# One core, f32: norms of the third block applied after the projection that follows them, the gated linear layer in another order, the expert gate moved

**Profiler page.** The page is one execution under the profiler, slowest core; times in us unless marked ns, Lnnn a source line. Parts: engine busy times, 40 slices in busy tenths (PEclk is TensorE's granted clock), DMA queues, the critical chain, the costliest instruction groups (busy, mean ns, idle before and its releaser), DMA issues.

```text
span 2509.7 us, 30195 instructions
## 1 busy us (share of the span) xinstructions
PE 2049.2 (82%) x12607; PEld 1211.2 (48%) x12607; DVE 586.2 (23%) x1650; ACT 322.7 (13%) x784; POOL 122.8 (5%) x164
## 2 busy tenths in 40 slices
PE   7999999897555666798765656669899999979999
PEld 3444547564222222485322322234578744547874
DVE  1223335822000000223000000033524302332330
ACT  1023311221000000102000000011411101201110
POOL 0100003600000000000000000011000000000000
PEclk9999999589888778899978787879899999969999
DMA  9876763017999999953999999984044335303430
GB/s 356 325 262 228 277 209 137 31 59 305 425 426 426 426 427 426 323 191 120 424 425 427 426 426 425 426 308 154 31 134 157 145 105 181 101 18 125 160 118 17
DMA packets 190494, 634.46 MB, mean 253 GB/s; under 512 B 7393, under 2 KB 89457, under 8 KB 157640
## 3 DMA queue, kind: packets, MB, share of 16 engines
q1 hardware_dynamic: 186000, 623.84, 64.1%
q0 software_dynamic: 1472, 5.76, 0.6%
q10 hardware_dynamic: 2936, 3.66, 0.4%
HBM read 632.14 MB, written 1.09 MB: 252 GB/s over the span
## 4 chain that ended last, share of the span: by engine, by line
PE 62%; DMA 30%; DVE 5%; ACT 1%; issue 1%; POOL 1%; SPq 0%; POOLq 0%; DVEq 0%; ACTq 0%
DMA ring<-in_moe_w_down 30%; PE bank L573 18%; PE bank L588 16%; PE bank L2126 6%; PE bank L1788 4%; PE bank L669 2%; PE bank L901 2%; PE bank L632 2%; PE bank L859 2%; PE bank L660 2%; PE bank L497 1%; PE bank L1772 1%; PE bank L1805 1%; DVE arena L1339 1%; PE bank L1149 1%
## 5 line engine op out<-in xcount | busy, mean ns | idle before, releaser
L1772 PE MATMUL bank<-ring,arena 128*32 128x256 f32 x4096 | 316.3, 465 | 198.9 <-DMA ring<-in_moe_w_up 122.0
L588 PE MATMUL bank<-hT,ring 128*128 128x256 f32 x1920 | 423.2, 384 | 4.3 <-DVE arena L2167 3.0
L588 PEld LDWEIGHTS bank<-hT,ring 128*128 128x128 f32 x1920 | 369.8, 193 | 57.5 <-issue 6.1
L573 PE MATMUL bank<-ring,hT 128*128 128x512 f32 (+3 forms) x864 | 356.1, 571 | 7.9 <-DVE hT L523 3.5
L1772 PEld LDWEIGHTS bank<-ring,arena 128*32 128x32 f32 x4096 | 143.7, 128 | 357.5 <-DMA ring<-in_moe_w_up 158.8
L573 PEld LDWEIGHTS bank<-ring,hT 128*128 128x128 f32 x864 | 161.6, 192 | 191.7 <-issue 188.7
L1788 PE MATMUL bank<-ring,arena 128*32 128x256 f32 x2048 | 168.7, 488 | 83.0 <-DMA ring<-in_moe_w_down 73.7
L1788 PEld LDWEIGHTS bank<-ring,arena 128*32 128x32 f32 x2048 | 76.4, 134 | 162.2 <-DMA ring<-in_moe_w_down 80.6
L2126 PE MATMUL bank<-ring,arena 128*128 128x512 f32 x352 | 151.4, 592 | 0.0
L1628 DVE TENSOR_TENSOR arena<-arena,bank 128x256 f32<-128x256 f32 x32 | 13.5, 421 | 513.2 <-ACT arena L1688 513.2
L2126 PEld LDWEIGHTS bank<-ring,arena 128*128 128x128 f32 x352 | 66.9, 190 | 83.3 <-issue 83.2
(11 more groups left out here) (319 smaller groups left out, 1682.6 us busy)
## 6 DMA issues: line engine op xcount, KB each, us to landing
ring<-in_moe_w_gate SPq DMA_DIRECT2D x64, 2048.0 KB, 26.7
ring<-in_moe_w_up SPq DMA_DIRECT2D x64, 2048.0 KB, 26.1
ring<-in_moe_w_down SPq DMA_DIRECT2D x64, 2048.0 KB, 26.1
ring<-in_ada_w SPq DMA_DIRECT2D x24, 2048.0 KB, 13.0
ring<-in_w_up SPq DMA_DIRECT2D x44, 1024.0 KB, 7.5
ring<-in_w_in SPq DMA_DIRECT2D x11, 2048.0 KB, 13.3
ring<-in_w_down SPq DMA_DIRECT2D x10, 2048.0 KB, 7.9
ring<-in_w_out SPq DMA_DIRECT2D x6, 2048.0 KB, 7.9
```

The costliest lines, as they stand in the source:

```text
L573: ins = t_.matmul(bank[b][:, 0:n], lhsT(k)[:, P * t:P * t + P], w[:, k, c0:c0 + n], start=(k == 0), stop=(k == kt - 1))
L588: ins = t_.matmul(bank[b][:, 256 * (j % 2):256 * (j % 2) + 256], w[:, k, P * j:P * j + P], rhs[:, k, :], start=(k == 0), stop=(k == 7), sk ...
L1772: ins = t_.matmul(bank[4][32 * j:32 * j + 32, at:at + 256], xs_now[b][:, 4 * (c % 2) + k, :], w[:, k, 256 * j:256 * j + 256], start=(c % 2 ...
```

**Old kernel.**

| what | value |
|---|---|
| median of 3 runs | 2510.86 us (2505.34 to 2511.07) |
| profiled execution: time, span | 2511.8 us, 2509.7 us |
| PE busy over the span | 2049.2 us (82%) |
| VectorE, ScalarE busy | 586.2 us, 322.7 us |
| mean granted TensorE clock | 0.891 |
| chain that ended last | PE 62%, DMA 30%, DVE 5%, ACT 1% |
| DMA share, 640 to 1070 us (first expert layer) | 1.01 |
| DMA share, 1150 to 1600 us (second expert layer) | 0.94 |
| DMA share, 1690 to 2510 us | 0.22 to 0.42, by stretch |
| up projection, layer 1 of the third block | 154.76 us for 11 steps |
| evictions and convolution of a step, mean of one | ACT 0.597 us x2; DVE 0.408 us x4 and 0.477 us x8 |
| memory attention, layer 0 (output norm beside it) | 1781.85 to 1800.58 us |
| memory attention, layer 1 (nothing beside it) | 2184.65 to 2199.81 us |

**Task.**

```python
# second block, end of each of its two layers, then its last norm
h = h + m[:, :, 5] * ec_moe(modulate(rms_norm_2(h, norm2_g[i]), m[:, :, 3], m[:, :, 4]), *moe)
...
return rms_norm_2(h, final_g)

# third block
def rms_norm_3(x, g):
    y = xf * lax.rsqrt(jnp.mean(xf * xf, axis=-1, keepdims=True) + EPS)
    return (y * g.astype(jnp.float32)).astype(x.dtype)

for i in range(DEPTH_3):
    h = rms_norm_3(x, attn_norm[i])
    if i % N_MIXERS == 0:
        proj = h @ w_in_diff[j]      # q, k, v (768 each), mem_q (256)
        mix = diff_attention(...)
    else:
        proj = h @ w_in_gla[j]       # q, k (384 each), v, r (768 each), gate_low (16), mem_q (256)
        mix = gla_attention(q, k, v, r, gate_low, ...)
    cross = memory_cross_attention(mem_q, mem, mem_norm[i], w_mem_kv[i], mem_qk_norm[i])
    x = x + jnp.concatenate([mix, cross], axis=-1) @ w_out[i]
    h = rms_norm_3(x, ffn_norm[i])
    x = x + conv_ffn(h, w_up[i], conv_w[i], conv_b[i], w_down[i])

def gla_attention(...):
    log_a = jax.nn.log_sigmoid(gate_low @ gate_w + gate_b) / GLA_GATE_TAU
    ...                              # scores in chunks of 64, states between chunks
    o = rms_norm_3(o, out_norm_g)
    return o * jax.nn.silu(r)

def conv_ffn(h, w_up, conv_w, conv_b, w_down):
    u = h @ w_up                     # then a depthwise convolution of width 3 over tokens -> c
    a, g = jnp.split(c, 2, axis=-1)
    return (jax.nn.silu(g) * a) @ w_down
```

**Patch.** Four things are changed. (1) The experts' gate is applied by VectorE to each expert's 128 x 256 output inside the loop, where ScalarE copied it; the end of the layer then only adds, in the order `SUMS = (2, 3, 0, 1)`. (2) In the third block TensorE turns x itself; the gain goes in at the eviction, and the reciprocal root per token at the eviction of the projection that follows: by ScalarE and VectorE as a scale per partition for the attention projections, by VectorE as a row along the tokens for the up projection, whose evictions move from ScalarE to VectorE. The second block's last norm and the third's first are combined this way. The turns stand inside the projection ahead or behind. `HALVES = ((0, 0), (1, 0), (0, 1), (1, 1))` is the order of (half, tile) in the last down chunk. (3) In the gated linear layer the pieces come as 0, 1, 2, 4, with the 16 gate columns from a small load of their own (`gla_low_pe`); r's piece (3) is projected between the steps of the linear attention, the norm of the memory queries stands there too, and the memory attention comes last, with the output norm in parts beside it. (4) The output is stored in two halves.

```diff
-ORDER3 = ((4, 0, 1, 2, 3), (4, 5, 0, 1, 3, 2))
+ORDER3 = ((4, 0, 1, 2, 3), (0, 1, 2, 4, 3))
...
+        def squares_act(tag, ready):
+
+            a = nc.scalar
+            waits(a, *ready)
+            a.activation(flat_p, x[:, 0, :], ACT.Square, accum_out=stats[:, 0:1]).then_inc(*act_s.signals(f"{tag}.ss0"))
...
+        def squares_dve(tag):
+            v = nc.vector
+            v.wait_ge(*dve_s.latest())
+            v.tensor_tensor_reduce(out=flat_s, in0=x[:, 1, :], in1=x[:, 1, :], scale=1.0, scalar=0.0, op0=ALU.mult, op1=ALU.add,
+                                   accum_out=stats[:, 1:2]).then_inc(*dve_s.signals(f"{tag}.ss"))
...
+        def raw_turn_pe(tag, i, b, tiles, before, by):
+
+
+            claim(b)
+            waits(nc.tensor, *before)
+            for n, (t, k) in enumerate(tiles):
+                ins = nc.tensor.transpose(bank[b][:, P * n:P * n + P], x[:, t, P * k:P * k + P], ident)
+            ins.then_inc(*pe_s.signals(f"{tag}.T{i}"))
+            lend(b, (by, f"{tag}.e{i}"))
...
+        def raw_pair_act(tag, i, b, k, dst, gain):
+
+            nc.scalar.wait_ge(*pe_s.after(f"{tag}.T{i}"))
+            for n in range(2):
+                nc.scalar.activation(dst[:, k + n, :], bank[b][:, 2 * P * n:2 * P * n + 2 * P], ACT.Copy, scale=gain[:, k + n:k + n + 1])\
+                    .then_inc(*act_s.signals(*([f"{tag}.e{i}"] if n else [])))
...
+        def raw_four_dve(tag, i, b, t, k, dst, gain):
+
+            nc.vector.wait_ge(*pe_s.after(f"{tag}.T{i}"))
+            nc.vector.tensor_tensor(dst[:, k:k + 4, P * t:P * t + P], bank[b][:, :].rearrange("p (k s) -> p k s", s=P),
+                                    gain[:, k:k + 4].unsqueeze(2).to_broadcast([P, 4, P]), ALU.mult).then_inc(*dve_s.signals(f"{tag}.e{i}"))
...
+                if scale is not None:
+                    ins = nc.scalar.activation(d, src, ACT.Copy, scale=scale(t)) if t == 0 else nc.vector.tensor_scalar(d, src, scale(t), None, ALU.mult)
+                else:
+                    ins = nc.scalar.activation(d, src, ACT.Copy) if t == 0 else nc.vector.tensor_copy(d, src)
...
                 stage(2 * i + (2 + b), b)
+                v.wait_ge(moe_used, 12 * i + (96 * l + 6 * b + 6))
+                v.tensor_tensor(ys[b], bank[6][:, 0:256], gate_y, ALU.mult).then_inc(moe_yc, 1)
...
             v.wait_ge(moe_comb, N_EXPERTS * (l + 1))
-            for j in range(4):
-                g = gates[:, 1, 256 * j:256 * j + 256].unsqueeze(1).to_broadcast([P, 2, 256])
-                tmp = s_buf[:, j % 2, :].rearrange("p (t n) -> p t n", t=2)
-                v.tensor_tensor(tmp, bank[j][:, :].rearrange("p (t n) -> p t n", t=2), g, ALU.mult).then_inc(*dve_s.signals())
-                v.wait_ge(*dve_s.latest())
+            if l:
+                v.tensor_tensor(final_gain, col("final_g_2", 0, 8), col("attn_norm_3", 0, 8), ALU.mult).then_inc(*dve_s.signals("final gain"))
+            for j in SUMS:
                 dst = x[:, :, 256 * j:256 * j + 256]
-                v.tensor_tensor(dst, dst, tmp, ALU.add).then_inc(*dve_s.signals(f"{tag}.x{j}"))
+                v.tensor_tensor(dst, dst, bank[j][:, :].rearrange("p (t n) -> p t n", t=2), ALU.add).then_inc(*dve_s.signals(f"{tag}.x{j}"))
...
-                a.wait_ge(moe_used, used + 6)
-                a.activation(ys[b], bank[6][:, 0:256], ACT.Copy).then_inc(moe_yc, 1)
...
-        def final_norm_dve():
+        def final_dve():
+
             v = nc.vector
-            norm_dve("nf")
-            v.wait_ge(*dve_s.latest())
-            waits(v, (act_s, "nf.xn0"))
             g = row(1, "final_g_2")
             for t in range(2):
-                v.tensor_tensor(x[:, t, :], xn[:, t, :], g, ALU.mult).then_inc(*dve_s.signals(f"final.x{t}"))
-            v.wait_ge(*dve_s.latest())
+                v.wait_ge(*dve_s.latest())
+                v.tensor_tensor(xn[:, t, :], x[:, t, :], g, ALU.mult).then_inc(*dve_s.signals())
+                v.wait_ge(*dve_s.latest())
+                v.tensor_tensor_reduce(out=flat_s, in0=xn[:, t, :], in1=xn[:, t, :], scale=1.0, scalar=0.0, op0=ALU.mult, op1=ALU.add,
+                                       accum_out=stats[:, 2 + t:3 + t]).then_inc(*dve_s.signals(f"final.gss{t}"))
...
+        def final_rows_dve():
+            v = nc.vector
+            g = row(1, "final_g_2")
+            v.wait_ge(*pool_s.after("final.rstd"))
+            v.wait_ge(*pe_s.after("ha0.T3"))
+            for t in range(2):
+                v.scalar_tensor_tensor(out=x[:, t, :], in0=x[:, t, :], scalar=stats[:, 6 + t:7 + t], in1=g, op0=ALU.mult, op1=ALU.mult)\
+                    .then_inc(*dve_s.signals(f"final.x{t}"))
...
+            for n, j in enumerate(SUMS):
+                raw_pair_act("ha0", n, 4 + j, 2 * j, hT, final_gain)
+            for t in range(2):
+                a.wait_ge(*act_s.latest())
+                a.activation(flat_p, x[:, t, :], ACT.Square, accum_out=stats[:, t:t + 1]).then_inc(*act_s.signals(*(["final.ss"] if t else [])))
...
+        def gla_low_pe():
+            t_ = nc.tensor
+            loaded2(t_, "w_low")
+            claim(4)
+            for k in range(8):
+                ins = t_.matmul(bank[4][0:16, 0:S], w_low[:, k, :], hT[:, k, :], start=(k == 0), stop=(k == 7))
+            ins.then_inc(*pe_s.signals("gate low"))
+            lend(4, (act_s, "gate low"))
...
+            await_chunk(t_, "gla3")
+            w = slot("gla3")
...
                         .then_inc(*pe_s.signals(f"score{i}"))
+                    for k in (2 * (i % 4), 2 * (i % 4) + 1):
+                        ins = t_.matmul(bank[2 + i // 4][:, :], hT[:, k, P * (i // 4):P * (i // 4) + P], w[:, k, :], start=(k == 0), stop=(k == 7))
+                    if i % 4 == 3:
+                        ins.then_inc(*pe_s.signals(f"gla3.acc{i // 4}", *(["used gla3"] if i == 7 else [])))
...
-                    if j >= 4:
-                        t_.wait_ge(*dve_s.after(f"gla o{j - 4}"))
-                    out_ = bank[j % 4]
+                    if j >= 2:
+                        t_.wait_ge(*dve_s.after(f"gla o{j - 2}"))
+                    out_ = bank[j % 2]
...
-                v.tensor_tensor(log_a[:, t, :], bank[4 + t][:, 0:384], row(2, "gla_gate_b_3"), ALU.add).then_inc(*dve_s.signals(*(["gla z"] if t else [])))
+                v.scalar_tensor_tensor(out=log_a[:, t, :], in0=bank[4 + t][:, 0:384], scalar=stats[:, 4 + t:5 + t], in1=row(2, "gla_gate_b_3"),
+                                       op0=ALU.mult, op1=ALU.add).then_inc(*dve_s.signals(*(["gla z"] if t else [])))
...
+            memory_norm = head_norm_parts("mem q1", p[:, :, MQ[1]:MQ[1] + 256], 4, row(2, "mem_qk_norm_3", 128, 64), before=[(act_s, "gla4.free0")],
+                                          scratch_to=s_buf)
...
+                next(memory_norm, None)
+
+        def gla_out_parts():
+            v = nc.vector
+            p = p3[1]
+            yield from head_norm_parts("gla norm", p[:, :, 0:768], NH3, row(2, "gla_out_norm_3"), width=DV)
+            yield
             v.wait_ge(*dve_s.latest())
             v.wait_ge(*act_s.after("silu r"))
             v.tensor_tensor(p[:, :, 0:768], p[:, :, 0:768], p[:, :, 1536:2304], ALU.mult).then_inc(*dve_s.signals("mixed1"))
...
+        def first_up_pe(l):
+
+
+            t_ = nc.tensor
+            tag, name = f"hf{l}", f"up{l}_0"
+            b = acc_banks(name)
+            await_chunk(t_, name)
+            w = slot(name)
+            claim(b, b + 1)
+            waits(t_, (act_s, f"{tag}.e0"), (act_s, f"{tag}.e1"))
+
+            def part(j, ks):
+                for k in ks:
+                    ins = t_.matmul(bank[b + j // 2][:, 256 * (j % 2):256 * (j % 2) + 256], w[:, k, P * j:P * j + P], xT[:, k, :],
+                                    start=(k == 0 and j % 2 == 0), stop=(k == 7), skip_group_check=True)
+                return ins
+
+            for j in range(4):
+                part(j, range(4))
+                if j == 0:
+                    raw_turn_pe(tag, 3, 7, [(1, 4 + i) for i in range(4)], [(dve_s, f"out3_{l}_1.x1")], dve_s)
+            claim(4)
+            t_.wait_ge(*pool_s.after(f"nf{l}.rstd0"))
+            t_.wait_ge(*pool_s.after(f"nf{l}.rstd"))
+            for t in range(2):
+                ins = t_.matmul(bank[4][:, P * t:P * t + P], stats[:, 4 + t:5 + t].to_broadcast([P, P]), ident, start=True, stop=True, skip_group_check=True)
+            ins.then_inc(*pe_s.signals(f"{tag}.rstd"))
+            lend(4, (dve_s, f"{tag}.rstd"))
+            waits(t_, (dve_s, f"{tag}.e2"), (dve_s, f"{tag}.e3"))
+            for j in range(4):
+                ins = part(j, range(4, 8))
+                if j % 2:
+                    ins.then_inc(*pe_s.signals(f"{name}.acc{j // 2}", *([f"used {name}"] if j == 3 else [])))
+            for t in range(2):
+                lend(b + t, (dve_s, f"{name}.free{t}"))
...
+                for half, t in HALVES if c == 5 else ((0, 0), (0, 1), (1, 0), (1, 1)):
```

(166 more changed lines are left out.)

171 lines of the change are left out of this document (105 added, 66 removed), and 1 row of the table COLS.

**Predicted.** The weights' transfer was taken to bound the expert loop, TensorE the rest. The terms, 17 + 2.8 + 8.4 + 5 + 7 + 6 + 2 - 2 + 1, gave 47 us saved: 2463 us, range 2452 to 2474 us.

**Outcome.** The edit saved 2.4% of the run time.

The changed kernel took 2450.28 us (median of 4 runs, 2448.03 to 2451.91), the kernel before, beside it, 2510.97 us: a ratio of 0.9759, 95% interval 0.9745 to 0.9774. The profiled execution has a span of 2446.2 us against 2509.7, 63.5 us less.

A forecast was written before the change was run, and what follows sets the result against it.

The forecast's parts named there:

- End of the second expert layer: Before the third block's first projection: TensorE's 21.7 us gap shrinks to about 3 us plus 1.5 us of turns, 17 us saved.
- Feed-forward norms: Output projection to first up projection, both feed-forward layers: of 6.5 us some 2.3 stay, 4.2 us saved twice, 8.4.
- A warmer clock behind the wait for the output norm: At the end, in the gated layer's last output projection: a warmer clock saves 2 us.
- Ahead of the gated layer: Between the down projection and the next product: of 7.1 us 2 stay, 5 us saved.
- Gated layer: In the gated linear layer: norm's wait 7 us, r's projection 6, less 2 lost in turns; 11 us saved.
- 7 for the norm's wait: Gated layer: the 11.62 us output norm wait goes behind the memory attention, which slows beside it; 7 us net saved.
- 6 for r: Linear attention's nine steps: r's 13.90 us projection fills the small matmuls; only 6 us counted, TensorE being listed busy.
- 2 lost in the turns: Gated layer: the turns of past and future now stand together and lose 2 us.
- First expert layer: End of the first expert layer: it loses only its four gate multiplies of 0.69 us, 2.8 us saved.
- store: End of the kernel: the halved output store gives 1 us.
- The rival: Up projections: VectorE frees banks late, 2.7 us stall in each of 22 steps, 59 us, about 2522 us; slower: chance 0.02.

**Why the prediction fell short.**

The direction was right, the time 1.7 us outside the range, the size 13.7 us short (60.7 against 47). The main cause of the gain is that TensorE no longer stands idle at the third block's norms: from the experts' sums to the memory's turn it went from 37.5 to 17.7 us, and behind the linear attention a wait of 11.6 us is gone. Of the 59.8 us that the stretches of the two traces account for, about 43 are waits and turning, and about 17 are the same matmuls in less time (2.0 in the first projection, 5.7 in the up projections, 1.7 in the last output projection, 7.3 in the linear attention with r). The main cause of the shortfall is the second kind: I gave it 8 us, 6 of them for a wrong reason, because I took what follows a wait to run at its own pace. The kernel before with its waits filled by matmuls of no use, all vector work as it was, took 2493.4 us against 2511.95, 18.5 us less.

- **End of the second expert layer, 17 us forecast.** 19.7 measured. The wait fell as forecast, to a first product 2.6 us after the sums (3 forecast); what was left out is the lower clock behind it. The 32 matmuls of the first projection took 15.8 us with a granted clock of 0.87; with filled waits 13.8. With this start put back alone the kernel took 2467.5 us, and those matmuls 15.6.
- **Feed-forward norms, 4.2 us each.** 7.4 and 8.7 measured. The wait itself was right (6.53 us between the two projections, of which 2.2 of turning are left, so 4.3). The step that failed is that the up projection would take as long as before: seven of its steps went from 99.8 to 96.7 us, the eleven of the second layer from 154.6 to 152. With these norms alone put back the kernel took 2467.3 us, and the seven steps 99.3.
- **A warmer clock behind the wait for the output norm, 2 us.** The last output projection went from 29.3 to 27.6 us once the turns now in it (1.3 us) are taken off. That is the number, but not by the wait: in the kernel with only the gated layer's old order put back, the wait of 11.6 us is there and the first 48 matmuls behind it took 20.67 us, as in the changed kernel; in two others, changed in other parts and without that wait, they took 22.3 and 22.4. So this term came out by luck.
- **Ahead of the gated layer, 5 us.** 6.4 measured, of which 0.9 is turning that moved into the projection, so 5.5: right.
- **Gated layer, 11 us in sum (7 for the norm's wait, 6 for r, 2 lost in the turns).** 13.2 measured. The wait of 11.6 us went behind the memory attention, which grew from 15.7 to 19.3 us, with 2.5 us of a new wait for a turned pair ahead of it: 5.5, less than forecast. r's projection beside the steps saved 7.3 (21.7 and 13.7 us apart before, 28.2 together). My reason for it was wrong, though: I took r's matmuls to fill idle time of the small ones, and in the kernel before there was hardly any. TensorE was listed busy there because it ran at a clock of 0.50; with r's large matmuls between them the small ones of a step took 1.44 us instead of 2.62. With r projected straight ahead of the steps the first five kept the clock of 1.00 but waited 0.3 to 1.0 us for VectorE in three places, which r's matmuls cover in the changed kernel; from the sixth on they took up to 2.63 us at a clock of 0.51. The 2 us that I took off for the turns of past and future didn't come: they wait 0.8 us in all, 2.3 before. With the old order alone put back the kernel took 2461.1 us (2456.4 to 2469.3) and its stretch 11.3 us more.
- **First expert layer 2.8, store 1.** 2.9 and 1.5: right.
- **The rival, VectorE's evictions stalling the banks.** It didn't happen: an up step takes 13.81 us with VectorE as evictor and took 13.81 with ScalarE.

The rule behind the missed term is in the Trainium skill, "TensorE: Matmul & The Clock Gate", section "What's actually happening": a gate halves the array's clock by how busy it has been. The traces agree: granted clocks of 0.50 and 1.00 over the same memory attention, 15.7 us long in the kernel before and 10.3 with filled waits. The section "HAM oscillation — how this bites in real kernels" of that page tells of a kernel in which each wait is paid again in slower matmuls behind it; the filled waits show the same here, 16.7 us of trace for 29 added matmuls, though not for every wait: the 11.6 us ahead of the last output projection cost it 1.7 us in the kernel before and nothing with the old order alone put back.

**What to carry to other kernels.**

Price a wait of TensorE twice: its own length, and what the rows behind it take above their length elsewhere in the same trace (here 3 us behind a gap of 6.5; behind one of 11.6, between nothing and 1.7). Where rows of small matmuls touch each other, read the granted clock before calling the engine full; large independent matmuls among them can shorten the small ones, as r's projection did here. When parts of a kernel bound by transfers vary by more than the term in question, compare stretches of the traces and not end times.

**What was not expected of the hardware.**

- Matmuls of no use made a kernel faster, by 18.5 us, with 29 of them.
- Small matmuls whose rows touch each other did not bring the higher clock back: in the kernel before the linear attention took 21.7 us, 21.4 of them busy, at a granted clock of 0.50. Where it began at the higher clock it lost it: after two steps with filled waits (granted clock 0.57 over all), after five behind a dense projection. Each time there were waits of 0.3 to 1.0 us in the steps before. Why it fell at that step stays open; the runs don't tell.
- The same code ended the expert layers at 1636.65 to 1647.28 us in the profiled executions of five builds, and took 122.8 to 126.9 us from the memory's turn to the first output projection. In the short executions the turn of the mix takes 1.9 us, in the long ones 3.7, so the clock came back at different moments. The 2.8 us by which the changed kernel's trace is shorter there belong to that scatter, and so may part of the difference between 63.5 us by the traces and 60.7 by the medians.
